# Sample attention of a hybrid NSA / Mamba-2 step: values of a pair issued behind the scores of the next pair, with new SBUF places and VectorE masks

## The edit

PE now issues the scores of pair p+1 ahead of the values of pair p; the sums and the turned output of a pair follow one pair later on VectorE and ScalarE. For that the value products move from PSUM bank 5 to bank 4. K and V get other places: V uses a to d, K uses c and d for the first pair, then e and f for each of the others. The order of the loads follows: V before K in the prologue (V1 and K1 change places on GpSimd), after the meeting V of the second pair, then K, window halves and V in turn. GpSimd makes the mask of the first pair alone, VectorE the other three, and GpSimd's two small memsets come ahead of its first load instead of behind it. The same five units are loaded ahead of the meeting.

```diff
@@ -2040,7 +2040,7 @@
 
             pool.wait_ge(pages_in, 16)
             pool.wait_ge(w_used, slot_at["w1"] + 4)
-            p4_load_unit(pool, "K", 1)
+            p4_load_unit(pool, "V", 1)
             for i in range(1, QT):
                 pool.wait_ge(pc_low, added(i))
                 cmp_sloped(pool, pool_do)
@@ -2049,7 +2049,7 @@
                 if i == 1:
                     pool.wait_ge(a_vev, 5)
                     pool.wait_ge(stored, 16)
-                    p4_load_unit(pool, "V", 1)
+                    p4_load_unit(pool, "K", 1)
         POOL.append(p3_pool)
 
 
@@ -2081,7 +2081,7 @@
 
         UNIT = {"a": ring[:, 0:2].rearrange("p s n -> p (s n)"), "b": ring[:, 2:4].rearrange("p s n -> p (s n)"),
                 "c": hT_flat[:, 0:4096], "d": dead_kv[:, 0:4096], "e": xT_flat[:, 0:4096], "f": sixth}
-        PLACE = {"K": (("a", "b"), ("e", "f"), ("c", "d"), ("a", "b")), "V": (("c", "d"), ("a", "b"), ("e", "f"), ("c", "d"))}
+        PLACE = {"K": (("c", "d"), ("e", "f"), ("e", "f"), ("e", "f")), "V": (("a", "b"), ("c", "d"), ("a", "b"), ("c", "d"))}
 
         def place(kind, b):
             return PLACE[kind][b // 2][b % 2]
@@ -2099,11 +2099,11 @@
         win_v = [win[:, b, 1024:2048].rearrange("p (j n) -> p j n", j=QT) for b in range(2)]
         unit_in = {name: sem(f"place_{name}_in") for name in UNIT}
         wk_in, wv_in = sem("win_k_in"), sem("win_v_in")
-        s_comb = sem("sample_mask_done")
         ss_mm, ss_s, ss_e, ss_t, ss_pt, ss_pv, ss_sum, ss_ot, ss_o = [sem(f"sample_sel_{n}") for n in (
             "scores", "biased", "exp", "turned", "turned_taken", "values", "summed", "out_turned", "out_taken")]
-        sw_mm, sw_s, sw_e, sw_t, sw_pt = [sem(f"sample_win_{n}") for n in (
-            "scores", "biased", "exp", "turned", "turned_taken")]
+        sw_mm, sw_s, sw_e, sw_t, sw_pt, sw_pv = [sem(f"sample_win_{n}") for n in (
+            "scores", "biased", "exp", "turned", "turned_taken", "values")]
+        VALUE_BANK = 4
         TURNS = [(0, 4), (4, 8), (8, 12), (12, 16), (16, 17)]
 
         def p4_load_unit(sp, kind, b, place_free=lambda: None):
@@ -2118,9 +2118,9 @@
 
         def p4_sp(sp):
             sp.wait_ge(w_used, slot_at["w1"] + 4)
+            p4_load_unit(sp, "V", 0)
+            sp.wait_ge(c_pre, 2 * NU)
             p4_load_unit(sp, "K", 0)
-            sp.wait_ge(c_pre, 2 * NU)
-            p4_load_unit(sp, "V", 0)
             sp.wait_ge(sc_pe, SC_PE["scores"])
             sp.dma_start(ali, t["const_ali"]).then_inc(late_in, 16)
             sp.dma_start(cn_late, t["const_n"][:, CN_P3:CONST_N["own_head"].start]).then_inc(late_in, 16)
@@ -2135,16 +2135,18 @@
             sp.wait_ge(met, 4)
             win_part(0, k_half, wk_in)
             win_part(0, v_half, wv_in)
-            for pr in range(PAIRS - 1):
-
-                p4_load_unit(sp, "V", 2 * pr + 2, lambda: sp.wait_ge(ss_mm, pr + 1))
+            p4_load_unit(sp, "V", 2, lambda: sp.wait_ge(ss_mm, 1))
+            sp.wait_ge(sw_mm, 1)
+            win_part(1, k_half, wk_in)
+            for pr in range(1, PAIRS - 1):
+                p4_load_unit(sp, "K", 2 * pr + 2, lambda: sp.wait_ge(ss_mm, pr + 1))
                 sp.wait_ge(sw_mm, pr + 1)
                 win_part(pr + 1, k_half, wk_in)
-                if pr + 2 < PAIRS:
-                    p4_load_unit(sp, "K", 2 * pr + 4, lambda: sp.wait_ge(ss_pv, pr + 1))
-                else:
-                    sp.wait_ge(ss_pv, pr + 1)
-                win_part(pr + 1, v_half, wv_in)
+                sp.wait_ge(sw_pv, pr)
+                win_part(pr, v_half, wv_in)
+                p4_load_unit(sp, "V", 2 * pr + 2, lambda: sp.wait_ge(ss_pv, pr))
+            sp.wait_ge(sw_pv, PAIRS - 1)
+            win_part(PAIRS - 1, v_half, wv_in)
         SP.append(p4_sp)
 
         def p4_pe(pe):
@@ -2154,6 +2156,8 @@
                 if pr >= 1:
                     pe.wait_ge(ss_s, pr)
                     pe.wait_ge(sw_s, pr)
+                if pr >= 2:
+                    pe.wait_ge(ss_sum, pr - 1)
                 for j in range(4):
                     for bb, gp in QUARTERS:
                         pe.matmul(ps[rows32(bb, gp), j, :], q_diag[gp][:, 2 * pr + bb],
@@ -2165,8 +2169,6 @@
                 last.then_inc(ss_mm, 1)
 
             def win_scores(pr):
-                if pr >= 1:
-                    pe.wait_ge(ss_sum, pr)
                 pe.wait_ge(wk_in, 32 * (pr + 1))
                 for bb, gp in QUARTERS:
                     last = pe.matmul(ps[rows32(bb, gp), 5, :], q_diag[gp][:, 2 * pr + bb], win_k[bb][:, gp],
@@ -2177,7 +2179,8 @@
 
                 if pr >= 1:
                     pe.wait_ge(ss_pt, 5 * pr)
-                    pe.wait_ge(ss_o, 4 * pr)
+                if pr >= 2:
+                    pe.wait_ge(ss_o, 4 * (pr - 1))
                 pe.wait_ge(sw_e, pr + 1)
                 for j in range(4):
                     last = pe.transpose(ps[:, 6, j * P:(j + 1) * P], Sw[:, j * P:(j + 1) * P], ident)
@@ -2197,45 +2200,49 @@
             def values(pr):
 
                 pe.wait_ge(ss_pt, 5 * pr + 5)
-                for bb in range(2):
-                    pe.wait_ge(*unit_there("V", 2 * pr + bb))
+                pe.wait_ge(s_diag, 4 + min(pr + 2, PAIRS))
                 pe.wait_ge(wv_in, 32 * (pr + 1))
 
                 def put(col, weights, rows, first, end):
                     for bb, gp in QUARTERS:
                         r, c = rows32(bb, gp), slice(gp * P, (gp + 1) * P)
-                        last = pe.matmul(ps[r, 5, col * P:(col + 1) * P], weights[:, r], rows(bb)[:, c],
+                        last = pe.matmul(ps[r, VALUE_BANK, (col + 1) * P:(col + 2) * P], weights[:, r], rows(bb)[:, c],
                                          start=first, stop=end)
                     return last
 
                 put(0, PTcs[0:NC, pr], lambda bb: vcS[0:NC, 2 * pr + bb], True, True)
                 for j in range(4):
                     put(1, PTw[:, j], lambda bb: win_v[bb][:, j], j == 0, False)
-                put(1, PTw[:, 4], lambda bb: vnew[:, 1], False, True)
+                put(1, PTw[:, 4], lambda bb: vnew[:, 1], False, True).then_inc(sw_pv, 1)
+                for bb in range(2):
+                    pe.wait_ge(*unit_there("V", 2 * pr + bb))
                 for j in range(NPAGE):
                     put(2, PT[:, j], lambda bb: v_rows(2 * pr + bb)[:, j], j == 0, False)
                 put(2, PT[:, NPAGE], lambda bb: vnew[:, 0], False, True).then_inc(ss_pv, 1)
 
             def turn_out(pr):
                 pe.wait_ge(ss_sum, pr + 1)
+                pe.wait_ge(ss_pt, 5 * min(pr + 2, PAIRS))
+                if pr == PAIRS - 1:
+                    pe.wait_ge(ss_o, 4 * pr)
                 pe.transpose(ps[:, 7, 0:P], o_rows, ident).then_inc(ss_ot, 1)
 
 
             scores(0)
             win_scores(0)
-            for pr in range(PAIRS):
+            turn(0)
+            for pr in range(1, PAIRS):
+                scores(pr)
+                win_scores(pr)
+                values(pr - 1)
                 turn(pr)
-                values(pr)
-                turn_out(pr)
-                if pr + 1 < PAIRS:
-                    scores(pr + 1)
-                    win_scores(pr + 1)
+                turn_out(pr - 1)
+            values(PAIRS - 1)
+            turn_out(PAIRS - 1)
             meet(pe, 2)
         PE.append(p4_pe)
 
         def p4_act(act):
-            act.wait_ge(s_comb, 2)
-
             def win_exp(pr):
                 act.wait_ge(sw_s, pr + 1)
                 act.activation(Sw, Sw, ACT.Exp, bias=few[:, 4, pr:pr + 1], scale=-1.0,
@@ -2246,21 +2253,7 @@
                 act.activation(S, S, ACT.Exp, bias=few[:, 8, pr:pr + 1], scale=-1.0,
                                accum_out=few[:, 9, pr:pr + 1]).then_inc(ss_e, 1)
 
-            for pr in range(PAIRS):
-                for part in (win_exp, exp) if pr else (exp, win_exp):
-                    part(pr)
-                if pr >= 1:
-                    act.wait_ge(ss_pv, pr)
-                act.wait_ge(sw_t, 2 * pr + 1)
-                act.activation(PTw[:, 0:4], ps[:, 6].rearrange("p (j n) -> p j n", j=4), ACT.Copy).then_inc(sw_pt, 1)
-                act.wait_ge(sw_t, 2 * pr + 2)
-                act.activation(PTw[0:NS, 4], ps[0:NS, 7, 0:P], ACT.Copy).then_inc(sw_pt, 1)
-                for k, (j0, j1) in enumerate(TURNS):
-                    act.wait_ge(ss_t, 5 * pr + k + 1)
-                    n = P if k < 4 else NS
-                    act.activation(PT[0:n, j0:j1], ps[0:n, 6 + k % 2, 0:(j1 - j0) * P].rearrange(
-                        "p (j n) -> p j n", j=j1 - j0), ACT.Copy).then_inc(ss_pt, 1)
-
+            def take_out(pr):
                 act.wait_ge(ss_ot, pr + 1)
                 for a in range(2):
                     for bb in range(2):
@@ -2270,6 +2263,26 @@
                         c0 = SEQ + (2 * pr + bb) * TS
```

(83 more changed lines are left out.)

## The computation

```python
def nsa_attend(q, q_pos, kc, vc, ks, vs, kw, vw, kw_pos):
    ...
        ls = (jnp.einsum("bqgrd,bqgksd->bqgrks", qg, k_sel).astype(f32) * scale
              - slopes[None, None, :, :, None, None] * dist_s[:, :, :, None].astype(f32))
        ps = masked_softmax(ls.reshape(b, qb, NSA_KV_GROUPS, NSA_GROUP_SIZE, top_n * SEL_BLOCK),
                            (dist_s >= 0).reshape(b, qb, NSA_KV_GROUPS, 1, top_n * SEL_BLOCK))
        ...
        o_s = jnp.einsum("bqgrks,bqgksd->bqgrd", ps.astype(vs.dtype), v_sel)
        ...
        lw = (jnp.einsum("bqgrd,bsgd->bqgrs", qg, kwb).astype(f32) * scale
              - slopes[None, None, :, :, None] * dist_w[None, :, None, None, :].astype(f32))
        pw = masked_softmax(lw, mask_w[None, :, None, None, :])
        o_w = jnp.einsum("bqgrs,bsgd->bqgrd", pw.astype(vw.dtype), vwb)
...
    o = gate[:, :, 0, :, None] * o_c + gate[:, :, 1, :, None] * o_s + gate[:, :, 2, :, None] * o_w
    y = o.astype(h.dtype).reshape(b, t, NSA_Q_DIM) @ w_out
```

## Where the time went without the edit

| | |
|---|---|
| time, median of 3 | 2257.15 us (2252.9 to 2266.67) |
| the profiled execution (its span) | 2251.4 us |
| its mean granted TensorE clock | 0.971 |
| PE busy | 2118.0 us, 94% of the span |
| DVE busy | 1415.5 us, 63% |
| POOL busy | 1043.2 us, 46% |
| ACT busy | 559.4 us, 25% |
| moved by DMA | 236.66 MB, mean 105 GB/s |

### Profiler output for the unedited kernel

One profiled execution on the slowest core, in us unless ns is written; L12 is line 12 of the kernel. 1 busy time (PEld: TensorE's weight loads), 2 busy tenths in 40 slices (PEclk: granted clock), 3 DMA queues, 4 the chain that ended last, 5 costly groups with the idle time before them and its releaser, 6 DMA issues.

```text
span 2251.4 us, 34692 instructions
## 1 busy us (share of the span) xinstructions
PE 2118.0 (94%) x11782; PEld 1667.4 (74%) x11782; DVE 1415.5 (63%) x2206; ACT 559.4 (25%) x1305; POOL 1043.2 (46%) x988
## 2 busy tenths in 40 slices
PE   8999999998898669999999999999998999999998
PEld 6867777887675457778887878888556778888787
DVE  4456878864884126756674358876898466556732
ACT  2112112113685222211210023242563012212000
POOL 3322000001311744878864235554694468888432
PEclk8999999998899789999999999999999999999999
DMA  4144352322212972522212222222241212122211
GB/s 175 57 131 144 91 181 75 98 65 80 97 39 67 333 278 75 196 103 89 99 52 103 81 90 75 75 95 81 95 168 77 112 38 113 75 78 99 77 74 70
DMA packets 87743, 236.66 MB, mean 105 GB/s; under 512 B 11441, under 2 KB 60722, under 8 KB 73234
## 3 DMA queue, kind: packets, MB, share of 16 engines
q1 hardware_dynamic: 66722, 191.97, 24.0%
q0 software_dynamic: 7024, 29.90, 4.0%
q10 hardware_dynamic: 13824, 12.59, 1.8%
HBM read 217.95 MB, written 23.73 MB: 107 GB/s over the span
## 4 chain that ended last, share of the span: by engine, by line
PE 68%; DVE 19%; SPq 3%; issue 3%; ACT 3%; DMA 2%; POOL 1%; ACTq 0%; DVEq 0%; POOLq 0%
PE ps L462 30%; PE ps L593 19%; PE ps L1277 6%; PE ps L1793 2%; PE ps L1806 2%; DVE sbuf L622 2%; PE ps L1826 1%; SPq L2116 1%; DMA sbuf<-w_gu 1%; DVE sbuf L2905 1%; DVE sbuf L2604 1%; PE ps L1190 1%; SPq L1117 1%; PE ps L1681 1%; PE ps L839 1%
## 5 line engine op out<-in xcount | busy, mean ns | idle before, releaser
L462 PE MATMUL ps<-sbuf 128*128 128x272 f32 x3452 | 807.9, 396 | 19.5 <-DMA sbuf<-w_nsa_in 8.2
L462 PEld LDWEIGHTS ps<-sbuf 128*128 128x128 f32 x3452 | 655.5, 191 | 169.0 <-issue 15.6
L593 PE MATMUL ps<-sbuf 128*128 128x272 f32 x2288 | 530.5, 393 | 11.1 <-POOL sbuf L616 3.4
L616 POOL TENSOR_TENSOR sbuf<-sbuf 128x256 f32<-128x256 f32 (+1 forms) x462 | 462.9, 1002 | 112.2 <-PE ps L593 67.8
L593 PEld LDWEIGHTS ps<-sbuf 128*128 128x128 f32 x2288 | 432.8, 190 | 108.3 <-issue 5.7
L1277 PE MATMUL ps<-sbuf 128*128 128x256 f32 (+1 forms) x1280 | 299.1, 393 | 7.1 <-ACT sbuf L1355 4.6
L1277 PEld LDWEIGHTS ps<-sbuf 128*128 128x128 f32 x1280 | 244.4, 192 | 59.5 <-issue 7.0
L520 POOL TENSOR_TENSOR sbuf<-sbuf 128x512 f32<-128x512 f32 (+2 forms) x46 | 81.7, 1777 | 351.8 <-PE ps L462 234.6
L489 ACT ACTIVATE sbuf<-ps 128x272 f32<-128x272 f32 x92 | 36.5, 397 | 620.9 <-PE ps L462 558.7
L632 ACT ACTIVATE sbuf<-ps 128x272 f32<-128x272 f32 x198 | 78.6, 397 | 409.3 <-PE ps L593 276.0
L2034 POOL MEMSET sbuf<- 128x512 f32 x1 | 0.5, 526 | 242.2 <-DVE sbuf L1486 242.2
(11 more groups left out here) (400 smaller groups left out, 2686.2 us busy)
## 6 DMA issues: line engine op xcount, KB each, us to landing
sbuf<-w_gu SPq DMA_DIRECT2D x44, 1024.0 KB, 5.6
sbuf<-w_down SPq DMA_DIRECT2D x32, 704.0 KB, 5.3
sbuf<-cmp_pages SPq DMA_DIRECT2D x160, 128.0 KB, 2.5
sbuf<-w_ssd_in SPq DMA_DIRECT2D x20, 1024.0 KB, 4.8
sbuf<-cmp_pages ACTq DMA_DIRECT2D x96, 128.0 KB, 3.2
sbuf<-w_nsa_in SPq DMA_DIRECT2D x9, 1024.0 KB, 4.8
sbuf<-sel_k SPq DMA_DIRECT2D x64, 128.0 KB, 2.5
sbuf<-sel_v SPq DMA_DIRECT2D x64, 128.0 KB, 5.6
```

What stands on the lines that cost most here:

```text
L462: last = pe.matmul(ps[:, bank_of(u, j), 0:HALF], a[:, kt * P:(kt + 1) * P], b[:, kt], start=kt == 0, stop=kt == kts - 1)
L593: last = pe.matmul(ps[:, bank, 0:HALF], weights[:, kt * P:(kt + 1) * P], moving[:, kt], start=k == 0 and kt == 0, stop=kt == KQ - 1, skip_ ...
L616: do(pool.tensor_tensor(one_or_both([place[name] for name in of]), one_or_both(x), one_or_both(y), ops[BLOCK_SUMS[of[0]][1]]), f_sums)
```

## Expected

The DMA engines were taken to bound the stage, so only work behind the last data shrinks: 811 + 8 = 819 us instead of 834.6. Thus 2257.15 less 15.5 gives 2242 us, range 2234 to 2254.

## Timing with the edit

Run time went down by 0.6%.

The changed kernel takes 2244.6 us, the kernel before 2258.53 us in the same series (medians of 18 runs each). The ratio is 0.994, 95% interval 0.9927 to 0.9952, that is 10.8 to 16.5 us gained. The forecast was 2242 us.

A forecast was written before the change was run, and what follows sets the result against it.

The forecast's parts named there:

- a stage 15.5 us shorter: End of the stage, where the next step's products start: moves from 834.6 to 819 us, about 15.5 us earlier.
- The DMA engines were said to set the time of the last data: Loads of the stage: DMA share 1.02 to 1.05 from 750 to 798 us; more overlap on PE cannot shorten them.
- Behind the last data only the values were to be left: Last pair: softmax and transposes run while V arrives; values (7.7 us with pause) and 2.2 us of sum, turn, meeting remain.
- the sum of the forecast: End of the stage: last data at 811 us plus 8 us of work behind them gives 819 us.
- The last data were forecast 92.7 us into the stage: Loads of the stage: some 31.7 MB at 345 GB/s need 92 us, from about 719 to 811 us.
- The work behind them was put at 8 us: After the last data: values, sum, turn and meeting, nearer 8 us without the pause, against 21.7 us before.
- The masks were said to lie off the path: Masks moved to VectorE: claimed to lie off the path that sets the stage's end; no size given.
- Keys in only two places: K single-buffered in e and f: delays keys until earlier scores are done, which busy DMA engines should hide; no size.
- its strongest way to a slower kernel: New order holds loads back: three pairs each idling the DMA engines 9 us, 27 us less 15.5, gives 2269 us.
- the idle time between the pairs: PE between pairs: the new order removes idle time, but the loads take that up; no size given.

## Looking back

### Why the forecast was right, and where its sizes were off

The forecast was 2242 us, from a stage 15.5 us shorter; the time fell by 13.9 us to 2244.6 us (interval of the gain 10.8 to 16.5 us), and the stage by 10.9 us in the traces. The stage is the stretch from the first scores of the samples to the first product of the output projection.

**The main cause of the gain is that the values of a pair stand behind the scores of the next, so that only the value products, and no softmax, are left when the last window rows are in.** From the window rows that release PE last to the first product of the output projection it was 21.7 us before and 10.2 us after. What is gone is the chain from the window scores of the last pair through exponentials and transposes to its values, 812.89 to 824.66 us before, 11.8 us. The granted clock behind the data was lower before (0.76 against 0.94), but it isn't the cause: the last value products with the pause between them take 7.70 us before and 7.84 us after. With the old pair order on the new places and masks the kernel took 2267.14 us, 22.5 us more than with the new order, and was even slower than the kernel before (ratio 1.0043, against 0.994 for the whole change). The 22.5 us hold more than the shorter tail, as the loads also stall there (below).

**The DMA engines were said to set the time of the last data, before as after.** That held: the last window rows release PE 94.6 us into the stage before and 95.1 us after, at a mean of 334 and 343 GB/s up to there and a DMA share of 1.00 and 1.01. It was shown by taking a half of the pages of eight units away (8.4 MB of 31.5 MB): the stage of the changed kernel fell from 105.4 to 89.0 us. With the same bytes in a quarter of the issues it stayed at 105.7 us, so issuing isn't what binds.

**Behind the last data only the values were to be left.** That held with little to spare. PE waited 0.42 us for the last window rows, as its own work on the last two pairs, begun when the last keys came in at 795.69 us, ended at 816.45 us. With a quarter of the issues, and with half of the pages, the last values waited for no data at all, and from the last keys to the projection it took 27.8 and 27.7 us. So the keys of the last pair matter as much as the rows that land last, 73.9 us into the stage in the changed kernel; the sum of the forecast had no such chain.

**This is why letting PE work during the softmax of a pair moved the time by 0.6% only.** In the changed kernel PE stands idle for 11.04 us ahead of the last pair's scores, until the keys land, and over the whole stage it waits 29.1 us for data, against 13.5 us before. With half of the pages of those eight units gone this wait is 1.01 us, and the two orders lie 15.3 us apart in place of 10.9 us.

**Two terms of the sum were too small.** The last data were forecast 92.7 us into the stage (31.7 MB at 345 GB/s) and came after 95.1 us. The rate was right, 343 GB/s; but 32.7 MB had been moved by then, since the first weights of the projection are issued at 811.38 us, 5.5 us ahead of the landing of the last window rows. That is 1.0 MB more than the sum held, or 2.8 us. Earlier rows would have won 0.42 us at most, as said. The work behind them was put at 8 us and took 10.2 us: the pause inside the last value products (1.55 us before) was left out of the term although the trace of before showed it, and it came back as 2.24 us. Together these are 2.4 and 2.2 us, which is the distance between the forecast 15.5 us and the measured 10.9 us of stage. What that pause is, the profile doesn't say ("issue"), and it wasn't tried.

**That 2242 us came so close is in part luck.** The stage fell by 4.6 us less than forecast in the traces, and the medians fell by 3.0 us more than the stage. These 3.0 us lie within the interval and weren't traced to anything. Each stage is read from a single trace, and single traces differ: in the eight of this case the first scores stand at 718.3 to 726.4 us, and what lies behind the stage takes 1414.9 to 1420.7 us.

**The masks were said to lie off the path.** Masks on VectorE and the earlier memsets, put alone into the kernel before, gave a ratio of 0.9997 (0.9979 to 1.0014). That allows a gain of at most 4.7 us, so a small share of the whole can't be excluded.

**Keys in only two places were expected to be hidden by the full DMA engines.** That is shown only together with the new order. With the old order on the new places GpSimd's loads of keys waited 20.6 us for scores, PE then waited 23.2 us for window values, the DMA share fell to 0.76 and 0.67 in two stretches of 16 us, and the stage took 124.1 us against 116.3 us. This is the mechanism that the forecast gave as its strongest way to a slower kernel. With the new order these loads wait for no scores: ahead of them stand 4.8 us a unit in which GpSimd waits for nothing that the profile shows, where its program reads the page numbers.

### What to carry to other kernels

Where a stage is bound by its loads, read from the trace what PE waits for last, and count the work from there to the end of the stage. In this kernel the new order won about that tail, and the idle time between the pairs came back as waiting for data. Then look at the wait before that one as well: here the chain behind the last keys ended only 0.42 us ahead of the last rows. Count the bytes of the next step too, if its loads are issued before the last rows have landed.

New buffer places and a new order of work belong together: judge what each place waits for with the order that will run. The keys with only two places cost nothing that could be seen when their scores came early, and 20.6 us of waiting when they came late. To test whether bytes bind, take away whole transfers, not a part of the partitions.

### What the runs showed of the hardware that was not expected

Loading 64 of the 128 partitions (0 to 63) halved the bytes of these loads and, in the stretch from 750 to 766 us, the rate, and left the DMA share as it was: 193 GB/s at a share of 1.04, against 369 GB/s at 1.05 with all partitions. The Trainium skill, page "SBUF — State Buffer", section "Door 1: The DMA port swizzle", says that partitions 0 to 63 reach 8 of the 16 ports and gives about 218 GB/s as their asymptote. The measured 193 and 207 GB/s (of 766 to 782 us) agree with it, as they stay below; no run here loaded 64 partitions out of both halves.

Larger transfers only made the issues longer while the DMA engines were full: with a quarter of the issues, four of 512 KB took 18.30 us on SyncE's queue, where sixteen of 128 KB had taken 8.66 us for the same keys, and PE got these keys 77.9 us into the stage in place of 73.9 us.
